# Weight copies started after the small loads, and an expert stage of 64 tiles of 128 rows instead of 48 of 256

## The diff under test

GpSimd waits for the twelve small loads of the convolution stage before it hands out the copies, and VectorE builds the second diagonal tile ahead of the angle arithmetic. The expert stage has 64 tiles of 128 rows: for each expert a main tile and, five tiles later in the same weight slot, a place tile. The place tile takes the expert's second 128 rows if it has any; the place of an expert that has none may take a further tile of another expert. For that purpose six indirect loads with a cast (`refill`) follow each main tile and overwrite the slot; where the expert keeps its place, their rows are out of bounds and skipped. Six slots replace four; the separate f32 buffers and the casts of ScalarE and VectorE go. Gate and up products have the tokens stationary and 512 weight columns moving, so that the hidden rows come out with the tokens on the partitions and are transposed before the down product. Loads for experts 2, 3 and 4 start in the routing stage. Every row of the residual input is now loaded in slots that become free in the expert stage. Cut to its core:

```diff
-NJ = 48
-NB = 4
+NJ = 2 * NE
+NL = 3 * NE
+NB = 6
+NXE = 8
+NYO = 4
 W13 = 16 * DE
 WROW = 24 * DE
-QROW = WROW // 4
-NOROW = 16384.0
+GROW = WROW // 6
+NOROW = 32768.0
...
+TILES = [(0, 0), (1, 0)] + [t for e in range(2, NE) for t in ((e, 0), (e - 2, 1))] + [(NE - 2, 1), (NE - 1, 1)]
+MAIN = {e: j for j, (e, kind) in enumerate(TILES) if kind == 0}
+PLACE = {e: j for j, (e, kind) in enumerate(TILES) if kind == 1}
...
-def copied(j):
-
-    return j % 3 == 1 and 1 <= j // 3 <= NCOPY
+def copied(e):
+
+    return e % 2 == 1 and 3 <= e < 2 * NCOPY + 3
...
 def conv_pool(pool, d, c, s, t):
     own = t.pool_own
+    pool.wait_ge(t.prm_ld, 64)
+    pool.wait_ge(t.mat_ld, 64)
+    pool.wait_ge(t.mask_ld, 64)
     cast_halves(pool, d, c, 0, CONV_HALVES)
...
     for a, b in PIECES:
         conv_diag_dve(dve, c, t, 0, a, b)
+    conv_diag_dve(dve, c, t, 1, 0, CW)
     conv_angle_dve(dve, c, s, t)
-    for m in range(1, 4):
+    for m in range(2, 4):
...
+def load_w(pool, d, m, e, part):
+
+    w = slice(part * 8 * DE, (part + 1) * 8 * DE)
+    pool.dma_start(out=m.wsl[e % NB][:, w], in_=d.I["w123"][e * 128:(e + 1) * 128, w]).then_inc((m.w13_ld if part < 2 else m.w2_ld)[e % NB], 16)
...
+def load_copied(sp, d, m, e, part):
+
+    r = (e - 3) // 2 * 128
+    w = slice(0, W13) if part == 0 else slice(W13, WROW)
+    sp.dma_start(out=m.wsl[e % NB][:, w], in_=d.wb_scr[r:r + 128, w]).then_inc((m.b13_ld if part == 0 else m.b2_ld)[e % NB], 16)
+
+
+def rt_sp(sp, d, c, m):
+    sp.wait_ge(c.wb_st, 32 * NCOPY)
+    load_copied(sp, d, m, 3, 0)
+    load_copied(sp, d, m, 3, 1)
...
-    load_w(pool, d, m, 3)
-    load_w2(pool, d, m, 3)
-    pool.wait_ge(m.wf_zero, 2)
-    pool.wait_ge(t.wrow_ready, 4)
-    gather_wf(pool, d, m, 0)
-    gather_wf(pool, d, m, 1)
-    pool.wait_ge(m.xe_zero, 3)
+    for e in (2, 4):
+        for part in range(3):
+            load_w(pool, d, m, e, part)
+    pool.wait_ge(m.xe_zero, 2)
     pool.wait_ge(t.slots_ready, 2)
-    for j in range(3):
+    for j in range(NXE):
...
+def refill(pool, d, m, e, q):
+
+    pool.indirect_dma_start(out=m.wsl[e % NB][:, q * GROW:(q + 1) * GROW], out_offset=None, in_=d.I["w123"].rearrange("r (q n) -> (r q) n", q=6),
+                            in_offset=bass.IndirectOffsetOnAxis(ap=m.wrow_i[:, q, e:e + 1], axis=0), bounds_check=m.w_bound, oob_is_err=False).then_inc((m.f13_ld if q < 4 else m.f2_ld)[e % NB], 16)
...
+def slot_next(j):
+
+    e, kind = TILES[j]
+    return e + NB if kind == 1 and e + NB < NE else None
...
+    load_copied(sp, d, m, 5, 0)
+    load_copied(sp, d, m, 5, 1)
     for j in range(NJ):
-        if copied(j):
-            r = (j // 3 - 1) * 128
-            sp.wait_ge(t.gu_ready, 2 * (j - NB + 1))
-            sp.dma_start(out=m.wsl[j % NB][:, 0:W13], in_=d.wb_scr[r:r + 128, 0:W13]).then_inc(m.b13_ld[j % NB], 16)
-            sp.wait_ge(t.dn_ready, 4 * (j - NB + 1))
-            sp.dma_start(out=m.wsl[j % NB][:, W13:WROW], in_=d.wb_scr[r:r + 128, W13:WROW]).then_inc(m.b2_ld[j % NB], 16)
-    for i in range(3):
-        sp.dma_start(out=m.x1[i][:], in_=d.x1_scr[i * 128:(i + 1) * 128, :]).then_inc(m.x1_ld[i], 16)
-    for i in range(3, 15):
-        if i % 6 == 3:
-            sp.wait_ge(t.dn_ready, 4 * (NJ - NB + (i - 3) // 6 + 1))
-        sp.dma_start(out=m.x1[i], in_=d.x1_scr[i * 128:(i + 1) * 128, :]).then_inc(m.x1_ld[i], 16)
+        e = slot_next(j)
+        if e is not None and copied(e):
+            sp.wait_ge(t.gu_ready, j + 1)
+            load_copied(sp, d, m, e, 0)
+            sp.wait_ge(t.dn_ready, 2 * (j + 1))
+            load_copied(sp, d, m, e, 1)
...
 def moe_pool(pool, d, c, t, m):
-    pool.wait_ge(t.tp_ready, 2)
-    gather_x(pool, d, m, 3)
+    for j in range(NJ + 3):
+        if 1 <= j and j + NXE - 1 < NJ:
+            pool.wait_ge(t.tp_ready, j)
+            gather_x(pool, d, m, j + NXE - 1)
+        if 2 <= j < NJ + 2:
+            pool.wait_ge(t.yo_lo, j - 1)
+            pool.wait_ge(t.yo_hi, j - 1)
+            scatter_y(pool, d, t, m, j - 2)
+            e, kind = TILES[j - 2]
+            if kind == 0:
+                pool.wait_ge(t.dn_ready, 2 * (j - 1))
+                for q in range(6):
+                    refill(pool, d, m, e, q)
+        for part in range(3):
+            e = slot_next(j - 1 - part) if 0 <= j - 1 - part < NJ else None
+            if e is not None and not copied(e):
+                pool.wait_ge(t.gu_ready, j - part)
+                if part == 2:
+                    pool.wait_ge(t.dn_ready, 2 * (j - part))
+                load_w(pool, d, m, e, part)
+    for w in range(NYO):
+        pool.wait_ge(t.ys_st[w], 16 * len(range(w, NJ, NYO)))
...
+def moe_hid_act(act, t, j):
+    act.wait_ge(t.ht_ready, j + 1)
+    if j >= 2:
+        act.wait_ge(t.dn_ready, 2 * (j - 1))
+    act.copy(t.hidT[j % 2][:], t.hidp[:]).then_inc(t.hidT_ready, 1)
+
...
+def moe_hT_pe(pe, c, t, j):
+    pe.wait_ge(t.hid_ready, j + 1)
+    if j >= 1:
+        pe.wait_ge(t.hidT_ready, j)
+    for k in range(4):
+        ins = pe.transpose(t.hidp[:, k, :], t.hid[j % 2][:, k * 128:(k + 1) * 128], c.identb[:])
+    ins.then_inc(t.ht_ready, 1)
 
 
 def moe_pe(pe, d, c, t, m):
     moe_T_pe(pe, c, t, m, 0)
     for j in range(NJ):
-        w = m.wsl[j % NB]
-        if j % 3 == 2:
-            pe.wait_ge(t.wf_act, 4 * (j // 3) + 3)
-            pe.wait_ge(t.wf_dve, 4 * (j // 3) + 3)
+        e, kind = TILES[j]
+        w = m.wsl[e % NB]
+        if kind == 1:
+            pe.wait_ge(m.f13_ld[e % NB], 64 * (e // NB + 1))
+        elif copied(e):
+            pe.wait_ge(m.b13_ld[e % NB], 16 * same_loads(e))
         else:
-            pe.wait_ge((m.b13_ld if copied(j) else m.w13_ld)[j % NB], 16 * own_loads(j))
-        pe.wait_ge(t.xT_lo, j + 1)
-        pe.wait_ge(t.xT_hi, j + 1)
-        for n in range(4):
-            if j >= 1 and n % 2 == 0:
-                pe.wait_ge(t.hid_ready, 2 * (j - 1) + n // 2 + 1)
-            for x in range(2):
-                for k in range(8):
-                    ins = pe.matmul(t.gup[:, n, x * 256:(x + 1) * 256], w[:, x * 4096 + k * DE + n * 128:x * 4096 + k * DE + (n + 1) * 128], t.xT[j % 2][:, k, :], start=(k == 0), stop=(k == 7))
-            if n % 2 == 1:
-                ins.then_inc(t.gu_ready, 1)
+            pe.wait_ge(m.w13_ld[e % NB], 32 * same_loads(e))
+        pe.wait_ge(t.xT_ready, j + 1)
+        if j >= 2:
+            pe.wait_ge(t.hid_ready, j - 1)
+        for x in range(2):
+            for k in range(8):
+                ins = pe.matmul(t.gup[j % 2][:, x, :], t.xT[j % 2][:, k, :], w[:, (8 * x + k) * DE:(8 * x + k + 1) * DE], start=(k == 0), stop=(k == 7))
+            if x == 0 and j >= 1:
+                moe_hT_pe(pe, c, t, j - 1)
+        ins.then_inc(t.gu_ready, 1)
         if j + 1 < NJ:
             moe_T_pe(pe, c, t, m, j + 1)
         if j >= 1:
             moe_down_pe(pe, t, m, j - 1)
+    moe_hT_pe(pe, c, t, NJ - 1)
...
-        m.wsl += [right("wsl%d" % i, [128, WROW], BF16, late_es) for i in range(2, NB)]
-        m.xe = [c.w_out_b[:, 2 * i:2 * i + 2, :] for i in range(3)]; m.xe_zero = sem("xe_zero"); m.xe_ld = sems("xe_ld", 3)
-        m.wf = [right("wf%d" % i, [128, QROW], F32, late_es) for i in range(2)]; m.wf_zero = sem("wf_zero"); m.wf_ld = sems("wf_ld", 2)
-        m.wrow_i = right("wrow_i", [128, 4, 16], I32, late_es); m.xrow_i = right("xrow_i", [128, 2 * NJ], I32, late_es); m.yrow_i = right("yrow_i", [128, 2 * NJ], I32, late_es)
+        m.wsl += [right("wsl%d" % i, [128, WROW], BF16, late_es) for i in range(2, NB - 1)]
+        m.xe = [c.w_out_b[:, i, :] for i in range(NXE)]; m.xe_zero = sem("xe_zero"); m.xe_ld = sems("xe_ld", NXE)
...
```

More of the change, by code:

```diff
@@ L1230, in store_n2, with same_loads @@
     sp.dma_start(out=d.n2_scr[j * 128:j * 128 + R, :], in_=t.n2b[j % 3][0:R, :]).then_inc(t.n2_st[j % 3], 16)
[L1233 to L1247, removed]
+def load_w(pool, d, m, e, part):
+    w = slice(part * 8 * DE, (part + 1) * 8 * DE)
+    pool.dma_start(out=m.wsl[e % NB][:, w], in_=d.I["w123"][e * 128:(e + 1) * 128, w]).then_inc((m.w13_ld if part < 2 else m.w2_ld)[e % NB], 16)
+def same_loads(e):
+    return len([i for i in range(e % NB, e + 1, NB) if copied(i) == copied(e)])
 def out_pool(pool, d, c, t, m):
@@ L1600 @@
[L1600 to L1610, removed]
+    dve.scalar_tensor_tensor(m.yrow_i[:], lst, -1.0, t.none[:], ALU.add, ALU.add).then_inc(t.slots_ready, 1)
+    dve.tensor_tensor(t.le[:], t.cum[:].unsqueeze(1).to_broadcast(B32), t.fnum[:].unsqueeze(2).to_broadcast(B32), ALU.is_le).then_inc(own.sem, own.up())
@@ L1613, in moe_sp @@
+def scatter_y(pool, d, t, m, j):
+    q = list_col(j)
+    pool.indirect_dma_start(out=d.ys_scr[:, :], out_offset=bass.IndirectOffsetOnAxis(ap=m.yrow_i[:, q:q + 1], axis=0),
+                            in_=t.yo[j % NYO][:], in_offset=None, bounds_check=m.y_bound, oob_is_err=False).then_inc(t.ys_st[j % NYO], 16)
+def slot_next(j):
+    e, kind = TILES[j]
+    return e + NB if kind == 1 and e + NB < NE else None
 def moe_sp(sp, act, d, c, t, m):
```

(85 more changed lines are left out.)

212 lines of the change are left out of this document (86 added, 126 removed).

## What the kernel has to compute

```python
def hier_moe(h, w_rg, b_rg, w_re, b_re, w1, w3, w2):
    hf = h.reshape(bsz * t, d)
    p_grp = softmax(hf @ w_rg + b_rg)                 # 4 groups
    p_top, g_idx = top_k(p_grp, 1)
    le = einsum('nd,dge->nge', hf, w_re) + b_re       # 8 experts in each group
    le_sel = take_along_axis(le, g_idx[:, :, None], axis=1)[:, 0]
    ev, ei = top_k(le_sel, 2)
    ew = softmax(ev) * p_top
    ...
    for e in range(32):                               # D_MODEL 1024, D_EXPERT 512
        hid = silu(hf @ w1[e]) * (hf @ w3[e])
        out = out + combine[:, e:e + 1] * (hid @ w2[e])

def layer(...):
    mod = silu(c) @ w_ada + b_ada
    n = rms_norm(x, g_norm_mix) * (1.0 + sc1) + sh1
    proj = n @ w_in
    ys, hr, hi = ssm_mixer(proj[..., :512], ...)      # linear recurrence, 32 groups of 64 complex states
    yc, new_buf = conv_mixer(proj[..., 512:], ...)    # gated, depthwise convolution over 31 rows, layer norm
    merged = concatenate([rms_norm(ys), rms_norm(yc)]) @ w_out
    x = x + gt1 * merged
    n2 = rms_norm(x, g_norm_ffn) * (1.0 + sc2) + sh2
    x = x + gt2 * hier_moe(n2, ...)
    # then the final rms_norm
```

## The kernel as it stood

| | before |
|---|---|
| median of 3 runs | 1730.68 us (1716.26 to 1731.47) |
| profiled execution | 1734.15 us |
| its span, slowest core | 1732.4 us |
| spans of the eight cores | 1702.7 to 1732.4 us |
| TensorE busy | 1194.1 us (69%) |
| VectorE busy | 738.9 us (43%) |
| ScalarE busy | 585.5 us (34%) |
| GpSimd busy | 509.1 us (29%) |
| software DMA queue: bytes, share | 151.37 MB, 53.8% of 16 engines' time |
| HBM read, written | 455.91 MB, 114.45 MB |

### Its profile

One profiled execution on the slowest core, in us unless ns is written; L12 is line 12 of the kernel. 1 busy time (PEld: TensorE's weight loads), 2 busy tenths in 40 slices (PEclk: granted clock), 3 DMA queues, 4 the chain that ended last, 5 costly groups with the idle time before them and its releaser, 6 DMA issues. The chain is left out here.

```text
span 1732.4 us, 23673 instructions; the slowest of 8 cores (1702.7 to 1732.4 us)
## 1 busy us (share of the span) xinstructions
PE 1194.1 (69%) x8394; PEld 754.7 (44%) x8394; DVE 738.9 (43%) x1001; ACT 585.5 (34%) x854; POOL 509.1 (29%) x472
## 2 busy tenths in 40 slices
PE   6499600067964347767980588899999999889375
PEld 2144300033443223325660466676767676566132
DVE  1264200047445695436757333333333433233356
ACT  1145100014455435523442233334333433233222
POOL 0000200006656851200000344444444544432000
PEclk9689855588986566878875799999999999989787
DMA  9855499970005999989844687788878889995485
GB/s 177 191 133 89 81 109 110 110 103 1 1 1 97 110 110 110 115 153 231 218 166 73 219 207 183 179 215 201 204 199 232 185 205 226 183 222 207 155 276 204
DMA packets 67356, 268.17 MB, mean 155 GB/s; under 512 B 31117, under 2 KB 31885, under 8 KB 53223
## 3 DMA queue, kind: packets, MB, share of 16 engines
q0 software_dynamic: 40160, 151.37, 53.8%
q1 hardware_dynamic: 26698, 114.51, 20.2%
q10 hardware_dynamic: 384, 0.79, 0.2%
HBM read 455.91 MB, written 114.45 MB: 329 GB/s over the span
## 5 line engine op out<-in xcount | busy, mean ns | idle before, releaser
L1771 PE MATMUL p_gup<-s_xT,s_wsl 128*128 128x256 bf16 x3072 | 349.3, 275 | 2.5 <-DVE s_xT L1742 2.5
L1771 PEld LDWEIGHTS p_gup<-s_xT,s_wsl 128*128 128x128 bf16 x3072 | 303.8, 99 | 52.5 <-issue 6.4
L1794 PE MATMUL p_dnp<-s_wsl,s_hid 128*128 128x512 bf16 x768 | 195.9, 394 | 54.0 <-ACT s_yo L1700 53.0
L782 PE MATMUL p_cps<-s_gluB,s_diag 128*128 128x512 bf16 (+1 forms) x620 | 118.1, 353 | 147.2 <-DVE s_diag L648 147.2
L1722 DVE TENSOR_TENSOR s_hid<-p_gup,s_sgs 128x512 bf16<-128x512 f32 x96 | 66.3, 690 | 205.5 <-ACT s_sgs L1687 196.5
L782 PEld LDWEIGHTS p_cps<-s_gluB,s_diag 128*128 128x128 bf16 x620 | 62.5, 101 | 204.4 <-issue 162.7
L1794 PEld LDWEIGHTS p_dnp<-s_wsl,s_hid 128*128 128x128 bf16 x768 | 69.2, 100 | 157.2 <-issue 101.5
L1665 ACT CAST s_wsl<-s_wf 128x1280 bf16<-128x1280 f32 x64 | 80.4, 1256 | 133.0 <-DMA s_wf<-w,s_wrow_i 124.6
L1394 POOL DMA_INDIRECT s_w_out_b<-n_scr,s_xrow_i x96 | 99.0, 1031 | 87.6 <-PE p_tpx L1751 61.8
L1596 POOL DMA_INDIRECT ys_scr<-s_yo,s_yrow_i x96 | 98.1, 1022 | 88.8 <-DVE s_yo L1735 57.4
L1687 ACT ACTIVATE s_sgs<-p_gup 128x512 f32<-128x512 f32 x96 | 57.3, 597 | 185.2 <-PE p_gup L1771 172.6
(11 more groups left out here) (362 smaller groups left out, 1849.6 us busy)
## 6 DMA issues: line engine op xcount, KB each, us to landing
wb_scr<-w POOLq DMA_DIRECT2D x26, 1536.0 KB, 105.7
s_wsl<-w POOLq DMA_DIRECT2D x19, 2048.0 KB
s_wsl<-wb_scr SPq DMA_DIRECT2D x13, 2048.0 KB
s_wsl<-w POOLq DMA_DIRECT2D x19, 1024.0 KB
s_gG<-ys_scr SPq DMA_DIRECT2D x16, 1024.0 KB, 8.9
s_wsl<-wb_scr SPq DMA_DIRECT2D x13, 1024.0 KB, 6.7
s_wa<-w_ada POOLq DMA_DIRECT2D x10, 1024.0 KB, 11.1
s_xt<-x_all SPq DMA_DIRECT2D x16, 512.0 KB, 29.6
```

What stands on the lines that cost most here:

```text
L782: ins = pe.matmul(out, t.diag[:, m, k, :], rhs, start=(k == 0), stop=(k == CW - 1))
L1771: ins = pe.matmul(t.gup[:, n, x * 256:(x + 1) * 256], w[:, x * 4096 + k * DE + n * 128:x * 4096 + k * DE + (n + 1) * 128], t.xT[j % 2][:, ...
L1794: ins = pe.matmul(t.dnp[h][:], t.hid[j % 2][:, k, s * 128:(s + 1) * 128], w[:, W13 + k * D + h * 512:W13 + k * D + (h + 1) * 512], start=( ...
```

## Measured

Run time went down by 9.0%.

The kernel with the change takes 1570.66 us (median of 4 runs, 1565.41 to 1574.99); four runs of the kernel before, on the same chip, gave 1725.81 us. The ratio is 0.9105 [0.9049, 0.9161]: 9% faster. The profiled execution took 1570.97 us, its span 1569.4 us.

The account below looks back on a forecast made before the run. Convolution's start was taken as bound by small loads queued behind weight copies, the new expert stage by DMA. Sum: 1730.7 - 125 (convolution) - 107 (experts) + 5 (routing) = about 1504 us, range 1440 to 1580 us.

Parts of the forecast that it names:

- step on the convolution stage: Start of convolution: small loads no longer queue behind weight copies; 130 us back, less about 5 us past the stage's end.
- step on the routing: Routing stage: the longer routing arithmetic costs some 5 us.
- step on the expert stage: Expert stage, 667 us: TensorE falls to 443 us, below DMA near 540 us; 560 us with stalls, 107 us less.
- 20 us for stalls: Expert stage: weights, refills and scatters sharing one queue stall it, taking DMA's limit near 540 us to 560 us.
- the way to end slower: Expert stage: refills and scatters queue behind weight loads, four output buffers too few, every place tile stalls; 1776 us; slower 0.03.
- expert term: Expert stage's entry in the sum: 107 us less.
- convolution term: Convolution stage's entry in the sum: 125 us less.

## Afterwards

### Why the prediction was right in its total and wrong in its second half

**The main cause of the measured gain is the order of the DMA work at the start of the convolution stage.** The kernel went from 1725.8 to 1570.7 us, a ratio of 0.9105 [0.9049, 0.9161]. The three waits ahead of the weight copies, with the earlier second diagonal, put alone into the old kernel, gave 0.9153 [0.9122, 0.9184], 145 us. The new expert stage alone gave 0.9987 [0.9944, 1.003]: nothing. The waits and the earlier diagonal were not run apart; that the waits do most of it is read from VectorE, which before waited 131.0 and 25.2 us for small loads and after for neither.

**The step on the convolution stage had the right mechanism, and its size was too small.** It said that the twelve small loads queued behind the weight copies, that VectorE's wait of 131.0 us for one of them and TensorE's of 134.7 us came from that, and that 130 us, less 5 us where the copies run past the stage's end, would come back. The trace shows 571 packets of the copies and 571 of the small loads in the same 130 us, with 24.5 kB in a packet of a copy; a load of 128 short rows took 137.9 us to land before and 2.7 us after. What was missed is a second wait of VectorE behind the same copies, 25.2 us, for a later load of that set: it stood just past the stretch that had been looked at. 131.0 + 25.2 = 156 us; 155 us came back ahead of the routing on core 3, and 145 us in the time of the kernel. The copies do run past the stage's end, with the DMA engines busy where they were idle before, and the recurrence stretch took 10 us longer (252.5 and 262.7 us on core 3) where 5 us had been allowed; the output projection and router's logits after it took 10 us less, for a reason that stays open.

**The step on the routing held.** It gave 5 us for the longer arithmetic; the tail between the lists' last product and the first gate product went from 17.0 to 20.9 us on core 3.

**The step on the expert stage failed: 107 us were forecast, and the slowest core got none.** It said that TensorE's work falls below that of the DMA engines, whose 540 us and 20 us of stalls then set the stage. Its parts, the first three by core 3, which shows only ordinary waits:

- That TensorE falls below the DMA work is right. 443 us were forecast for TensorE; it was busy 414.5 us of the 566 us between first and last gate product, where it had been busy 555 of 610 us. The DMA work stayed at 532 us of the 540 forecast, 94% of the stretch. With the refills left out altogether it took 526 to 538 us with the DMA engines 95 to 97% busy: that is about the floor of the bytes. On the cores without the late starts told of below, half of the bytes of the casting weight loads brought it to 457 to 471 us.
- The 20 us for stalls were too few, and the window was wrong. The 560 us were forecast for the whole stage, but in the kernel after 21 us of it lie ahead of the first gate product and 24 us behind the last, where the DMA work does not set the time. In between, the stretch is 566 us over 532 us of DMA work, 34 us of stalls. 21 + 532 + 34 + 24 = 611 us against 665 us before, so 53 us were gained in place of 107.
- TensorE's waits are at place tiles, whose refill stands behind casting weight loads in the same queue: 17 times, 135.0 us in all, on core 3, and one tile of every four takes 12 to 19 us in place of 6.3 us. This is what was named as the way to end slower, at a quarter of the tiles. Most of these 135 us pass while the DMA engines work, and so cost nothing beyond the bytes: on core 3 the engines stood idle for 34 us of the stretch, and still for 24 us with the refills left out (on cores 0 to 2 for 45 to 48 us, and for 18 to 25 us without refills). By this estimate 10 to 28 us of a core's stalls hang on the refills. The four output buffers, named beside them, cost little: ScalarE waits for one 5 times on core 3, 10.8 us in all. The Trainium skill, page "DMA: Bandwidth & Descriptors", section "SWDGE vs HWDGE vs iDMA", says that only one queue is allocated to the DMAs that GpSimd issues; the trace agrees, with all of its loads, gathers and scatters in one software queue and a median of 13.6 us from a refill's issue to its landing on core 3.
- On the cores of one die a cost came in that no step had. After GpSimd issues an expert's six refills, ScalarE's copy of the transposed hidden rows starts up to 9.0 us after the transposes are recorded as ended, while ScalarE is free; in sum 82 to 155 us for a core in 56 tiles, against 8 to 9 us on the other die, where each start comes the usual 0.15 us after them. TensorE waits 87.2 us for this copy on core 7. Core 7, the slowest of them, gained nothing: 657 us before and 668 us after from the lists to the final mix, with the DMA engines at 0.87 of its 622 us between gate products, and it sets the time of the kernel.

**That the many gathers bring this on is shown, how they do it is not.** With three refills of double length in place of six, and so the same bytes and the same result, the kernel took 1521.3 us, some 50 us less than the change as it stands, and the late starts were nearly gone (8 to 21 us in sum on every core). Its ratio to the kernel before is 0.8814 and that of the waits for the small loads alone 0.9153, so in this form the new expert stage does pay, with some 58 us. With six refills over half of the partitions, and so as many skipped rows as in those three, it took 1593.1 us and they stayed. With none it took 1499.5 us, where the kernel before took 1711.9 us in place of 1725.8: a ratio of 0.876, some 60 us below the whole change. Half of the bytes in the casting loads, which should have moved the limit, gave 1550.3 us (0.906), some 8 us, because the stretch of gate products shortened by only 13 to 27 us on the cores with late starts and by 91 to 109 us on the others. So the refills cost some 60 us of the 107; most of that hangs on their number of 192, and with it on GpSimd's issuing and the completions, which were not separated. Whether the transposes themselves, their signal or its arrival is late can't be read here, since on that die a quarter to a third of the signals' records are missing and matmul ends are modelled. In every trace the late starts are on the cores that miss records, so the writing of the profile may itself take part; no run excludes it. Nor is it settled why it is one die: it was cores 4 to 7 in the run of the whole change, cores 0 to 3 with the new expert stage alone, with half of the bytes and with half of the rows.

**The sum.** 1504 us were forecast, 1571 us measured, 67 us more. The expert term was 107 us too large for the core that ends last, the convolution term 20 to 30 us too small, and the kernel before took 5 us less beside the change than the 1730.7 us that the sum starts from. The errors partly cancelled, and the time still lay within 1440 to 1580 us, near its upper end. That was luck in part: the total held because the term with the sure mechanism was the larger one, not because the second was understood.

### What to carry to other kernels

Before handing bulk copies to a queue, let the small loads that the next stage starts with land: here they had many short packets and got one turn for each 24.5 kB packet of the copies. When an engine's limit moves to DMA, size the gain only between the first and the last instruction for which DMA is the limit, and count the gathers as well as their bytes: every one of the 192 refills, nearly all with all rows skipped, took GpSimd 0.99 to 1.05 us and 0.27 us to the next, and 96 with rows of double length did the same work at the same price each. Read a stage on a core of each die, since the one that gained 53 us here was not the one that set the time.

### What the runs showed of the hardware that was not expected

- Two queues shared the DMA engines by packets, not by bytes: 571 packets of 24.5 kB and 571 packets of some 90 bytes in the same 130 us, so that 0.05 MB took as long as 13.99 MB. SyncE's own issuing was held up with it: one `dma_start` of that set took 28.77 us of its sequencer, and 0.43 us in the kernel after.
- With 192 refills beside the 128 gathers and scatters of rows, an engine's start after another's signal came up to 9.0 us late on one die, in just under half of the tiles, in sum 82 to 155 us for a core; with 96 refills of the same bytes the sum was 8 to 21 us on every core. It was always the die whose trace misses the most records.
- After such a stop TensorE ran at the lower of its two levels, 1.2 GHz, for a while. On core 7 eight products of 512 columns took 3.57 us after a wait of 6.74 us, and 1.89 us where no wait stood ahead of them. The granted clock of the expert stage fell from 0.96 to 0.88 on core 3, where TensorE's busy share fell from 0.91 to 0.73, so slower products take back part of what the smaller work saves.
